# Two blocks of a transformer on one core: in the paired attentions, the probabilities of the next step are turned ahead of the value products

**Profile.** How to read it: one execution, slowest core, us unless ns; L and a number is a source line. 1 busy time by engine, 2 the same in 40 slices (tenths; PEclk the granted TensorE clock), 3 DMA queues, 4 the chain that set the end, 5 groups by cost and what they waited for, 6 DMA issues and landing times.

```text
span 2244.8 us, 22462 instructions
## 1 busy us (share of the span) xinstructions
PE 2045.8 (91%) x8674; PEld 1065.3 (47%) x8674; DVE 848.3 (38%) x1698; ACT 394.1 (18%) x850; POOL 233.4 (10%) x273
## 2 busy tenths in 40 slices
PE   7989999999999999899989889898688899899895
PEld 3456666444766567345433334333355433334342
DVE  4756773464877126955211011110543311111111
ACT  2241000133100121753000000000342100000001
POOL 2000000000100000420121111111000111111110
PEclk9999999999999999999999899999899899999998
DMA  8864888342788612114899999999745799998996
GB/s 281 225 215 119 299 303 306 132 179 102 256 309 305 215 38 84 67 53 163 338 389 418 403 409 357 402 418 421 276 164 216 300 417 423 417 411 336 415 419 254
DMA packets 130828, 631.63 MB, mean 281 GB/s; under 512 B 16004, under 2 KB 18212, under 8 KB 104384
## 3 DMA queue, kind: packets, MB, share of 16 engines
q1 hardware_dynamic: 108064, 575.10, 65.0%
q0 software_dynamic: 19120, 33.31, 6.0%
q10 hardware_dynamic: 3568, 22.21, 2.6%
HBM read 625.46 MB, written 26.57 MB: 290 GB/s over the span
## 4 chain that ended last, share of the span: by engine, by line
PE 66%; DMA 24%; DVE 6%; ACT 2%; issue 2%; SPq 1%; ACTq 0%; DVEq 0%; POOLq 0%
DMA ring<-ex_up 21%; PE PS L1563 16%; PE PS L1236 10%; PE PS L1225 9%; PE PS L685 6%; PE PS L1163 6%; PE PS L1581 4%; PE PS L588 3%; PE PS L2515 2%; DMA ring<-a_w_qkv 2%; PE PS L1553 1%; PE PS L1201 1%; DVE arena L2909 1%; PE PS L1572 1%; PE PS L1021 1%
## 5 line engine op out<-in xcount | busy, mean ns | idle before, releaser
L1563 PE MATMUL PS<-ring,arena 128*64 128x512 f32 x976 | 481.3, 651 | 85.7 <-DMA ring<-ex_up 84.1
L1566 PE MATMUL PS<-ring,arena 128*64 128x512 f32 x992 | 489.1, 651 | 0.0
L1563 PEld LDWEIGHTS PS<-ring,arena 128*64 128x64 f32 x976 | 140.1, 149 | 363.0 <-issue 338.6
L1890 DVE COPY arena<-PS 128x512 f32<-128x512 f32 x64 | 44.3, 692 | 623.4 <-PE PS L1553 623.4
L1581 PE MATMUL PS<-ring,arena 128*64 128x512 f32 x1008 | 230.2, 598 | 1.6 <-DVE arena L1886 1.6
L1236 PE MATMUL PS<-ring,arena 128*128 128x512 f32 x512 | 222.6, 592 | 0.0
L1225 PE MATMUL PS<-arena,ring 128*128 128x256 f32 x896 | 196.9, 380 | 0.0
L1225 PEld LDWEIGHTS PS<-arena,ring 128*128 128x128 f32 x896 | 169.2, 190 | 32.6 <-issue 10.1
L1236 PEld LDWEIGHTS PS<-ring,arena 128*128 128x128 f32 x512 | 97.0, 190 | 115.1 <-issue 114.3
L1693 ACT ACTIVATE arena<-PS 64x512 f32<-64x512 f32 x65 | 38.3, 589 | 617.8 <-PE PS L1563 584.6
L1566 PEld LDWEIGHTS PS<-ring,arena 128*64 128x64 f32 x992 | 142.2, 149 | 0.0
(11 more groups left out here) (317 smaller groups left out, 2221.4 us busy)
## 6 DMA issues: line engine op xcount, KB each, us to landing
ring<-ex_down SPq DMA_DIRECT2D x63, 2048.0 KB, 22.8
ring<-ex_up SPq DMA_DIRECT2D x62, 2048.0 KB, 21.9
ring<-ex_gate SPq DMA_DIRECT2D x61, 2048.0 KB, 16.9
ring<-ffn_w SPq DMA_DIRECT2D x32, 2048.0 KB, 12.8
ring<-mod_w SPq DMA_DIRECT2D x24, 2048.0 KB, 9.7
ring<-a_w_qkv SPq DMA_DIRECT2D x8, 2048.0 KB, 31.6
ring<-b_w_qkv SPq DMA_DIRECT2D x6, 2048.0 KB, 9.6
ring<-w_in_ab SPq DMA_DIRECT2D x3, 2048.0 KB, 9.2
```

Source lines behind the costliest of these rows:

```text
L1563: g = pe.matmul(PS[0:CAP, u, :], xT[:, k, :], gate[k], start=(k == 0), stop=(k == KD - 1))
L1566: h = pe.matmul(PS[CAP:P, u, :], xT[:, k, :], up[k], start=(k == 0), stop=(k == KD - 1))
```

**Starting point.**

| attention | steps | keys x heads of a step | what else runs in it |
|---|---|---|---|
| first | 8 | 384 and 768 columns a head, in turn | |
| second | 16 | 128 and 256 columns a head, in turn | a part P of the output projection on PE (`first_unit`, line 1163) after S(i) of each odd iteration i from 3 to 17, which waits for O(i-3) |
| third | 16 | 512, 512, 256, 256 columns a head | convolution: products on PE (line 2546), taps on VectorE (line 2909), parts on ScalarE and GpSimd |
| fourth | 8 | 512 columns a head | a sink in the softmax (lines 1097, 1067 and 1120) |

**Reference program.**

```python
def softmax_attend(logits, v, eq):
    m = jnp.max(logits, axis=-1, keepdims=True)
    p = jnp.exp(logits - m)
    den = jnp.sum(p, axis=-1, keepdims=True)
    o = jnp.einsum(eq, p / den, v.astype(jnp.float32))
    return o, (m + jnp.log(den))[..., 0]
...
def _attend(q, k, v, mask, sink):
    s = jnp.einsum('bkgqd,bksd->bkgqs', q, k).astype(jnp.float32) * (HEAD_DIM ** -0.5)
    ...
    return jnp.einsum('bkgqs,bksd->bkgqd', p.astype(v.dtype), v)
```

**Modification.** In `pe_pairs` the block that issues V(i-2) moves behind the block that issues T(i-1). Neither block changes: the instructions, their operands and their waits are the same, as are the other engines' programs. Line numbers move with the blocks: after the change T is line 1024 and V is line 1037, which before was T's.

```diff
                 if between:
                     between(2 * i)
-                j = i - 2
-                if j >= 0:
-                    pe.wait_ge(s.copied, b0.copied + a.copies_to[j + 1])
-                    if j:
-                        pe.wait_ge(s.out, b0.out + j)
-                    blocks = a.steps[j].width // P
-                    for m in range(blocks):
-                        for u in range(2):
...
-                    mm.then_inc(s.values, 1)
                 j = i - 1
                 if 0 <= j < n:
                     blocks = a.steps[j].width // P
...
                         if m % 4 == 3 or m == 2 * blocks - 1:
                             mm.then_inc(s.turned, 1)
+                j = i - 2
+                if j >= 0:
+                    pe.wait_ge(s.copied, b0.copied + a.copies_to[j + 1])
+                    if j:
+                        pe.wait_ge(s.out, b0.out + j)
+                    blocks = a.steps[j].width // P
+                    for m in range(blocks):
+                        for u in range(2):
...
+                    mm.then_inc(s.values, 1)
                 if between:
                     between(2 * i + 1)
```

More of the change, by code:

```diff
@@ L1040, in pe_pairs @@
                             mm.then_inc(s.turned, 1)
+                j = i - 2
[6 more added lines that the diff above has]
+                        for u in range(2):
+                            col = (u * blocks + m) * P
+                            mm = pe.matmul(PS[u * HD:(u + 1) * HD, a.out_bank, 0:P], a.steps[j].values[u][m],
+                                           a.probsT[j % len(a.probsT)][:, col:col + P],
+                                           start=(m == 0), stop=(m == blocks - 1))
+                    mm.then_inc(s.values, 1)
                 if between:
```

**Estimate beforehand.** PE's waits for copies before value products, 3.7 and 1.0 us, bounded any gain by some 4.7 us. Losses of 0.8 + 1.9 + 0.7 + 0.4 = +3.8 us on 2249.27 gave 2253 us, range 2246 to 2259.

**Outcome.** New time over old: 1.0029, so close to no change.

The changed kernel takes **2256.63 us** (median of 9 runs, 2250.16 to 2259.32) against 2248.26 us for the kernel before (9 runs, 2245.22 to 2254.49): a ratio of **1.0029**, 95% interval 1.0015 to 1.0042, or +6.5 us between +3.4 and +9.4. (The two medians alone lie 8.4 us apart; the middle one of all differences between a run after and a run before is 6.5.) A second comparison, 12 runs against 22, gave 1.0015 (0.9998 to 1.0032), +3.4 us. A small loss, under half a per cent; the forecast of +3.8 lies in both intervals, in the first near its lower end.

A forecast was written before the change was run, and what follows sets the result against it.

The forecast's parts named there:

- the forecast of +3.8: Whole kernel: the losses of the four attentions, 0.8 + 1.9 + 0.7 + 0.4, make it +3.8 us slower.
- First attention, +0.8: First attention: score products slightly later each pair, and value products delayed uncovered at its end; +0.8 us together.
- The steady part: First attention: score products come about 0.07 to 0.1 us later each pair of steps; four pairs, +0.3 us.
- The standstill: First attention: PE's unexplained 2.36 us stop, taken as unchanged; if place-bound, inside step 5's value products; bounds -2.4 and +0.5.
- Second attention, +1.9 (0.5 to 3.3): Second attention: +0.2 us for each of seven wide steps, +1.4, and +0.5 at its end; between +0.5 and +3.3.
- The ring: Second attention: chain through normalising, turning, value products, scores, projection and output copy takes 4.49 us, 0.30 over 4.19.
- the seam: Second attention: full-width projection and narrow turning now stand side by side, saving 0.1 us a pair; ends 0 and 0.2.
- Third attention, +0.7: Third attention's end: step 15's copy waits for step 14's value products behind the last turning; +0.7 us, ends 0 and 1.5.
- Fourth attention, +0.4: Fourth attention's end only: the last copy starts later, after turning and then value products; +0.4 us, ends 0 and +0.6.
- Faster: Rival, first and second attentions: turning fills all PE waits of 3.7 and 1.0 us, giving 2244.6 us; 10 in 100.
- The clock: Rival, second attention: new gaps keep or drop PE's clock to 1.2 GHz; +18 us, time 2271; 8 in 100.
- No change: Rival: second attention's mode-change saving pays its delay, the first's stall absorbs the rest; about 2249.5 us; 10 in 100.

The follow-up runs named there:

- the profile of narrow T first: Changed kernel, but in the second attention turning goes ahead of value products only where the turning is narrow and the value products wide; 2246.1 us, one run.
- the single turn above: Kernel before, with turning ahead of value products in only one turn of the loop in each attention; 2247.12 us in one run.
- the first attention alone: Kernel before, with the new order in the first of the four attentions only; 2250.5 us in one run.
- the second alone: Kernel before, with the new order in the second of the four attentions only; 2256.22 us in one run.
- the third with V(12) first: Changed kernel, but in the third attention step 12's value products stand ahead of step 13's turning again, in that one turn; 2261.18 us in one run.
- the fourth alone: Kernel before, with the new order in the last of the four attentions only; 2244.4 us in one run.
- the second profile after: The changed kernel once more, nothing else altered, against the kernel before; 2253.62 us (12 runs), ratio 1.0015.

**Why the prediction was right, point by point.**

The sign, the size and the mechanism held: the turning fills no wait, since T finds its N unwritten, and what waits for V pays. Term by term:

- **First attention, +0.8.** In the profile after it is 1.6 us shorter, which is the disturbances' doing. Between undisturbed profiles (no low clock, no standstill) it is 35.55 and 35.73 us in the old order and 36.93 in the new (the profile of narrow T first): **+1.3**. The steady part was +0.3 and is +0.4 (from N(2) to N(7) 19.51 us for 19.08 and 19.09); the end was +0.5 and is +0.9 (from N(7) to the end 6.54 for 5.60 in both; +0.93 in the single turn above). The step that was mis-sized is "T(7) may start on C(6)'s first copy, some 0.4 before its last, which makes it +0.4": T(7) could not start then, because it waits for N(7). The +0.8 worked out just before, without that, was nearer.
- **The standstill.** It was said to fall inside V(5) if it is bound to a place, and so it does, in the profile after and in that of the first attention alone: below.
- **Second attention, +1.9 (0.5 to 3.3).** Four profiles of the old order have 38.93 us on average and four of the new one (the two of the changed kernel, the second alone, the third with V(12) first) 41.44. A part of the spread is the clock's: in the old order the attention has 38.38, 38.74, 38.95 and 39.63 us where its low stretch begins 1.4, 2.1, 2.6 and 4.4 us after the first S, in the new one 41.24 to 41.61 where it begins 2.4 to 3.1. At like places the loss is **+2.4**: six periods from V(1) to V(13) 1.4, the end 0.6, and some 0.4 up to V(1), for which the prediction had no term. The ring was named right; the period came out at 4.42, predicted as 4.19 + 0.2. Here S and P take 1.59 us to T (1.69 to V before) and T(narrow) 0.31 for 0.36, so the seam is worth 0.15 where 0.1 was taken; N to T to V(narrow) takes 1.04 where 0.97 was. The end is +0.60, predicted 0.5. From P to a half-width V it is 1.06 us and to a full-width T 0.96, a seam of 0.10 us. The prediction drew here on the Trainium skill, TensorEngine Tiling (Array Packing), Key Properties, which says that a change of tiling mode drains the engine. The trace agrees with it by those 0.10 us, but no run separates a drain from what else differs between the two.
- **Third attention, +0.7.** Measured **+1.0**. The size came out near by luck, since the step is wrong: not C(15) behind V(14) but S(15) behind V(12) behind T(13), which the prediction had only as its upper end ("if the later S(15) also pushes N(15) in VectorE's queue"). "In the middle V has room before VectorE reaches O: +0" looked at O and overlooked that S stands behind V as well. The named step is real, 0.51 us, and hidden behind the larger.
- **Fourth attention, +0.4.** Measured +0.42 and +0.43.
- **Sum, +3.8.** 1.3 + 2.4 + 1.0 + 0.4 = 5.1 us, each term above or at its forecast. It lies between the +6.5 and the +3.4 of the two comparisons and inside both intervals.
- **Rivals.** *Faster* fell: waits of 3.7 us became waits of 3.9. *The clock* fell: after the start of the second attention, from 510.1 to 541 us, the granted clock is 1.00 in the profile after, and the low stretch ahead of it is as long in the old order. *No change* fell in the rows, and in the time by the first comparison; the second alone would not exclude it.

**What to carry to other kernels.**

In an engine that takes its work in order, moving an operation forward moves everything behind it back until that operation's input is there: ask of each instruction that now stands behind it, the next step's too, who waits for it. A delay in a ring is paid in every turn, one under another engine's spare work only in the last turn that has no such work left; two delays at one end need not add up. Before a stall is filled, look whether the work put there is ready; here its input came later than the one that was waited for.

**What the runs showed that had not been expected.**

**PE stands still at a place in the program.** In the profile before, PE stops after V(5) and one transpose behind S(7), 25 matrix instructions as the trace counts them (V twice). In the profile after it stops after six transposes and 19 of V(5), again 25:

```profile
165.97 0.87 PE L1024 MATMUL PS<-const,arena 128*128 128x128 f32 x6
166.77 1.31 PE L1037 MATMUL PS<-arena 128*64 128x128 f32 x19
168.50 0.54 PE L1037 MATMUL PS<-arena 128*64 128x128 f32 x5 [0.42 <-issue]
```

So the place goes with the count of instructions, not with what they are. Its length does not: 0.4 to 2.9 us in eight of the fourteen profiles, none in six, in either order. Around that time the transfers show one packet of instructions, 16 KB; in the profile before, in the window from 166.9 to 168.3 us:

```profile
q8 instruction: 1, 0.02, 4.3%
```

In all eight PE goes on 1.2 to 1.4 us after that packet's end, and in the six PE reached the place later than that (the packet from 163.1 to 164.1 us in the profile with the fourth alone, PE there at 166.8). That PE waits there for its own instructions is what these rows suggest; nothing was tried that moves the fetch, and it stays argued.

**The clock's low stretches come and go.** In the second attention one of 6.8 to 6.9 us stands at the start in every profile. In the first there are none to three, in the fourth one to two, with the same order of the attention; the one in the first attention of the second profile after costs 1.4 us (38.29 for 36.93). They are part of why an execution of one kernel differs from the next. What decides them was not found. Standstills above 2 us stand in four of the eight profiles with the new order in the first attention and in two of the six with the old one; 10 us or more of low clock in the fourth attention in five of eight and three of six. That is too few to tell whether the order makes either more frequent, and if it does, that loss would come on top of the 5.1 us.
